# Readout of the state space stage in four terms, its skip term as a matmul, and a new order of the work around it

## The edit

- GpSimd only makes the products with cosine (`qc`) and sine (`qs`) of each quad, two buffers of each; the subtract and the add are gone. PE's readout takes four terms instead of two: real weights on the cosine part, imaginary weights on the sine and cosine parts, and a negated copy of the real weights, which ScalarE makes.
- The skip term is a matmul with a diagonal matrix `d_diag`, loaded from memory (128 x 640), in place of an operation of VectorE and the buffer `ypre`; gelu reads PSUM.
- VectorE makes all five chunks of angles first, and its sums over q and k and their normalizing stand between the recurrences. The first half of the output weights is made in two parts around recurrence 1.
- PE's order of projections, drives and readouts is new. q and k are turned in pairs of chunks, in banks 1, 0, 1; the scores use banks 4 to 7, 0 and 1 and come ahead of the last readout.

```diff
@@ sync
-            sp.dma_start(d_bglu[:, :, :], A["d_bglu"]).then_inc(ld_c, 16)
+            sp.dma_start(d_diag, A["d_diag"]).then_inc(ld_att, 16)
+            sp.dma_start(b_glu[:, :], A["b_glu"]).then_inc(ld_att, 16)
@@ tensor, turn_qk and scores
-                for j in range(3):
-                    if j == 0:
-                        pe.wait_ge(qkv_copied, 5)
-                    elif j == 1:
-                        pe.wait_ge(ypre_ready, 4)
+                for j in range(QCH):
+                    if j < 2:
+                        pe.wait_ge(qkv_copied, 5 + j)
                     else:
-                        pe.wait_ge(z_ready, QUADS)
...
                 if hh == 0:
-                    pe.wait_ge(qkT_copied, 6)
+                    pe.wait_ge(z_ready, QUADS)
+                pe.wait_ge(qkT_copied, 2 * (hh // 2) + 2)
@@ tensor, readout
                 if a == 0:
-                    pe.wait_ge(c0_ready, 1)
+                    pe.wait_ge(ld_att, 64)
+                    pe.wait_ge(direct_ready, 1)
+                if a >= 2:
+                    pe.wait_ge(gelu_ready, a - 1)
+                pe.matmul(y[:, 0:SEQ], d_diag[:, a, :], u_hop[:, a].rearrange("p s t -> p (s t)"), start=True, stop=False)
+                pe.matmul(y[:, HOPS:2 * HOPS], direct[:, a, :], u_hop[:, a, 1, :], start=False, stop=False)
+                if a == 0:
                     pe.wait_ge(c_ready, 1)
+                    pe.wait_ge(minus_ready, 2)
                 pe.wait_ge(q_ready, a + 1)
-                if a >= 2:
-                    pe.wait_ge(ypre_ready, a - 1)
+                terms = ((0, qc[a % 2], 0), (2, qs[a % 2], 1), (1, qs[a % 2], 0), (1, qc[a % 2], 1))
                 for hop in range(2):
-                    for part in range(2):
+                    weights = out_c[hop] + [minus_c[hop]]
+                    for n, (w, q, part) in enumerate(terms):
                         for x in range(4):
...
@@ tensor, order
             project_u(3)
-            drive(1)
             project_u(4)
             project_qkv(0, 0)
             project_qkv(0, 1)
-            direct_terms()
             project_qkv(1, 0)
-            readout(0)
+            drive(1)
             project_qkv(1, 1)
-            drive(2)
             project_qkv(2, 0)
             project_qkv(2, 1)
-            readout(1)
-            drive(3)
             project_qkv(3, 0)
             project_qkv(3, 1)
             project_qkv(4, 0)
+            drive(2)
+            project_qkv(4, 1)
+            direct_terms()
+            project_qkv(5, 0)
+            project_qkv(5, 1)
+            readout(0)
+            drive(3)
+            readout(1)
             readout(2)
             drive(4)
-            project_qkv(4, 1)
-            project_qkv(5, 0)
+            turn_qk()
             readout(3)
-            turn_qk()
-            project_qkv(5, 1)
-            readout(4)
             for hh in range(HEADS):
                 scores(hh)
+            readout(4)
@@ vector, order
-            angle(0)
-            angle(1)
+            for c in range(QUADS):
+                angle(c)
             factor()
-            angle(2)
             recurrence(0)
-            first_c()
+            first_c(0)
             recurrence(1)
-            angle(3)
+            first_c(1)
             recurrence(2)
-            skip_added(0)
-            angle(4)
+            qk_squares()
             recurrence(3)
-            skip_added(1)
+            qk_normed()
             recurrence(4)
-            skip_added(2)
-            qk_squares()
-            skip_added(3)
-            qk_normed()
-            skip_added(4)
             score_added()
@@ scalar
             def gelu(c):
-                act.wait_ge(ypre_ready, c + 1)
+                act.wait_ge(y_done, c + 1)
...
+            def negated(hop, ready, count):
+                act.wait_ge(ready, count)
+                act.activation(minus_c[hop], out_c[hop][0], ACT.Copy, scale=-1.0).then_inc(minus_ready, 1)
@@ gpsimd
                 pool.wait_ge(z_ready, a + 1)
-                pool.tensor_tensor(qc, z, rot[0], ALU.mult)
-                pool.tensor_tensor(qs, z, rot[1], ALU.mult)
-                pool.drain()
                 if a >= 2:
                     pool.wait_ge(y_done, a - 1)
-                pool.tensor_tensor(x[:, :, 0, :], qc[:, :, 0, :], qs[:, :, 1, :], ALU.subtract)
-                pool.tensor_tensor(x[:, :, 1, :], qs[:, :, 0, :], qc[:, :, 1, :], ALU.add).then_inc(q_ready, 1)
-                pool.drain()
+                pool.tensor_tensor(qc[a % 2], z, rot[0], ALU.mult)
+                pool.tensor_tensor(qs[a % 2], z, rot[1], ALU.mult).then_inc(q_ready, 1)
```

More of the change, by code:

```diff
@@ L77, in build @@
         conv_taps = sb("conv_taps", [P, KD, 3])
-        d_bglu = sb("d_bglu", [P, 2, CHW])
+        b_glu = sb("b_glu", [P, CHW])
         qk_gain = sb("qk_gain", [P, 2])
@@ L104, in build @@
         zz = [quad(5120 + 1024 * b) for b in range(2)]
-        xx = [quad(7168), quad(12832)]
-        qc, qs = quad(10272), quad(11552)
+        qc, qs = [quad(7168), quad(10272)], [quad(12832), quad(11552)]
         alpha = scr[:, 8192:8352].rearrange("p (i a) -> p i a", i=PAIRS)
@@ L112, in build @@
         v_tmp = [by_pair(11552 + 640 * j) for j in range(2)]
-        c_tmp = [by_pair(6144), ring[:, 2, 3072:3712].rearrange("p (i j) -> p i j", i=PAIRS)]
+        c_tmp = [keep[:, 6144 + 640 * j:6784 + 640 * j].rearrange("p (i j) -> p i j", i=PAIRS) for j in range(2)]
+        minus_c = ssm_bt
         p_tmp = [by_pair(12832 + 640 * j) for j in range(2)]
@@ L118, in build @@
                  [by_pair(16032), by_pair(16672)]]
-        ypre = scr[:, 17408:17920].rearrange("p (b t) -> p b t", b=2)
-        att_s = scr[:, 17920:18176]
+        d_diag = scr[:, 17312:17952].rearrange("p (a n) -> p a n", a=CHW)
+        att_s = scr[:, 17952:18176]
         qkv = scr[:, 18176:20480].rearrange("p (t w c) -> p t w c", t=NT, w=3)
@@ L186, in build @@
                                                       sem("q_ready"), sem("y_done"))
-        ypre_ready, gelu_ready = sem("ypre_ready"), sem("gelu_ready")
+        minus_ready, gelu_ready = sem("minus_ready"), sem("gelu_ready")
         qk_squared = sem("qk_squared")
@@ L653, in project_qkv @@
                     last.then_inc(qkv_done, 1)
-            TURN_BANK = (1, 3, 4)
-            SCORE_BANK = (4, 5, 6, 7, 1, 3)
+            TURN_BANK = (1, 0, 1)
+            SCORE_BANK = (4, 5, 6, 7, 0, 1)
             def turn_qk():
                 pe.wait_ge(qk_ready, 1)
-                for j in range(3):
-                    if j == 0:
-                        pe.wait_ge(qkv_copied, 5)
-                    elif j == 1:
-                        pe.wait_ge(ypre_ready, 4)
-                    else:
-                        pe.wait_ge(z_ready, QUADS)
-                    for half in range(2):
-                        ch = 2 * j + half
+                for j in range(QCH):
+                    if j < 2:
+                        pe.wait_ge(qkv_copied, 5 + j)
+                    else:
+                        pe.wait_ge(qkT_copied, 2)
+                    for w3 in range(2):
                         for t in range(NT):
-                            last = pe.transpose(bank[TURN_BANK[j]][:, (2 * half + t) * P:(2 * half + t + 1) * P],
-                                                qkv[:, t, ch // 3, (ch % 3) * P:(ch % 3 + 1) * P], ident)
+                            last = pe.transpose(bank[TURN_BANK[j]][:, (2 * w3 + t) * P:(2 * w3 + t + 1) * P],
+                                                qkv[:, t, w3, j * P:(j + 1) * P], ident)
                     last.then_inc(qkT_done, 1)
@@ L715, in direct_terms @@
             def direct_terms():
-                pe.wait_ge(c0_ready, 1)
+                pe.wait_ge(c0_ready, 2)
                 for i in range(PAIRS):
@@ L728, in readout @@
                 if a == 0:
-                    pe.wait_ge(c0_ready, 1)
+                    pe.wait_ge(ld_att, 64)
[5 more added lines that the diff above has]
+                if a == 0:
                     pe.wait_ge(c_ready, 1)
+                    pe.wait_ge(minus_ready, 2)
                 pe.wait_ge(q_ready, a + 1)
-                if a >= 2:
-                    pe.wait_ge(ypre_ready, a - 1)
+                terms = ((0, qc[a % 2], 0), (2, qs[a % 2], 1), (1, qs[a % 2], 0), (1, qc[a % 2], 1))
                 for hop in range(2):
-                    for part in range(2):
+                    weights = out_c[hop] + [minus_c[hop]]
+                    for n, (w, q, part) in enumerate(terms):
                         for x in range(4):
                             r = 32 * x
[L738 to L743, removed]
+                            last = pe.matmul(y[r:r + 32, hop * HOPS:(hop + 1) * HOPS], weights[w][:, 4 * a + x, :],
+                                             q[:, x, part, :], start=False, stop=(hop == 1 and n == 3))
+                last.then_inc(y_done, 1)
             project_u(0)
@@ L784, in _ @@
```

(77 more changed lines are left out.)

## What the kernel has to compute

```python
# state space part (u: 640 of the projected columns)
lam_bar = exp(lam * step)
b_bar   = (lam_bar - 1) / lam * B
states  = associative_scan(a = lam_bar, b = b_bar @ u)        # complex
y = real(C @ states) + d_skip * u
y = gelu(y)
y = y * sigmoid(y @ w_glu + b_glu)

# attention part
q = rms_norm(q, q_norm) * 64 ** -0.5
k = rms_norm(k, k_norm)
s = q @ k.T + bias           # three dilated patterns in one bias
o = softmax(s) @ v
# then: concat(y, o) @ w_out, residual, and 32 experts by a two-level router
```

## Where the time went without the edit

| what | value |
|---|---|
| median of three runs | 1181.73 us |
| the profiled execution's own time | 1180.95 us |
| its span in the trace | 1178.9 us |
| PE busy | 892.6 us, 76% |
| DMA read from memory | 437.60 MB, 372 GB/s over the span |
| granted clock of TensorE, 30 to 34 us / 34 to 36 / 36 to 38 / 38 to 40 | 1.00 / 0.73 / 0.50 / 0.91 |
| the same, 82 to 86 us / 86 to 90 / 90 to 92 / 92 to 94 / 94 to 96 | 1.00 / 0.52 / 0.50 / 0.76 / 1.00 |
| idle time of PE, 30 to 34 us and 82 to 90 us | 2.92 us and 6.71 us |
| VectorE begins to add the scores to the bias | 97.62 us |
| the exponentials begin / end on ScalarE | 103.49 / 108.87 us |
| VectorE begins to scale the probabilities | 109.19 us |
| last line of the chain before the queue's waits fill it | 195.12 us |

### Profiler output for the unedited kernel

How to read it: one execution, slowest core, us unless ns; L and a number is a source line. 1 busy time by engine, 2 the same in 40 slices (tenths; PEclk the granted TensorE clock), 3 DMA queues, 4 the chain that set the end, 5 groups by cost and what they waited for, 6 DMA issues and landing times.

```text
span 1178.9 us, 20612 instructions
## 1 busy us (share of the span) xinstructions
PE 892.6 (76%) x9332; PEld 541.2 (46%) x9332; DVE 212.9 (18%) x488; ACT 142.9 (12%) x331; POOL 55.1 (5%) x35
## 2 busy tenths in 40 slices
PE   8878989676666666665689999978766568667675
PEld 6646566343333333332358865644433334334333
DVE  7994231000000000000022225100000000000000
ACT  5235021000000000000020002100000000000001
POOL 3770000000000000000000000000000000000000
PEclk9998999897988888888799999988889886987878
DMA  9336679999999999999999544999999999999997
GB/s 351 126 144 281 289 294 420 424 420 424 422 424 420 423 423 423 424 422 423 420 387 389 228 190 167 394 422 421 422 424 422 421 422 422 423 424 422 422 423 290
DMA packets 62509, 440.07 MB, mean 373 GB/s; under 512 B 6480, under 2 KB 8528, under 8 KB 21584
## 3 DMA queue, kind: packets, MB, share of 16 engines
q1 hardware_dynamic: 62416, 438.67, 90.1%
HBM read 437.60 MB, written 1.05 MB: 372 GB/s over the span
## 4 chain that ended last, share of the span: by engine, by line
SPq 59%; PE 21%; DMA 9%; DVE 2%; issue 1%; ACT 1%; DVEq 0%
SPq L317 48%; SPq L324 10%; DMA ring<-in_w_expert_up 8%; PE psum L845 6%; PE psum L516 3%; PE psum L468 2%; DMA ring<-in_w_in_conv 2%; PE psum L560 1%; PE psum L500 1%; PE psum L822 1%; PE psum L862 1%; PE psum L536 1%; PE psum L458 1%; ACT stage L1527 0%; DVE ring L1280 0%
## 5 line engine op out<-in xcount | busy, mean ns | idle before, releaser
L516 PE MATMUL psum<-ring,keep 128*32 128x256 f32 x4096 | 325.2, 474 | 242.8 <-issue 122.7
L516 PEld LDWEIGHTS psum<-ring,keep 128*32 128x32 f32 x4096 | 156.4, 131 | 399.2 <-issue 206.5
L1022 DVE TENSOR_TENSOR stage<-stage,psum 128x128 f32<-128x128 f32 x64 | 18.4, 288 | 757.1 <-ACT stage L1399 757.1
L560 PE MATMUL psum<-ring,keep 128*32 128x256 f32 x1536 | 92.8, 382 | 1.3 <-ACT keep L1404 1.3
L845 PE MATMUL psum<-keep,ring 128*128 128x256 f32 x384 | 83.7, 380 | 4.1 <-DMA ring<-in_w_in_conv 2.5
L1399 ACT ACTIVATE stage<-psum 128x128 f32<-128x128 f32 x64 | 17.7, 277 | 561.6 <-PE psum L516 561.6
L845 PEld LDWEIGHTS psum<-keep,ring 128*128 128x128 f32 x384 | 72.7, 190 | 14.7 <-DMA ring<-in_w_in_conv 3.1
L536 PE MATMUL psum<-stage,keep 32*128 32x256 f32 x1024 | 75.8, 411 | 1.0 <-ACT stage L1410 1.0
L500 PEld LDWEIGHTS psum<-keep 128*128 128x128 f32 x512 | 61.5, 197 | 15.5 <-issue 15.5
L500 PE MATMUL psum<-keep 128*128 128x128 f32 x512 | 67.2, 286 | 0.7 <-DVE keep L1004 0.7
L560 PEld LDWEIGHTS psum<-ring,keep 128*32 128x32 f32 x1536 | 45.4, 109 | 41.4 <-issue 17.0
(11 more groups left out here) (226 smaller groups left out, 591.6 us busy)
## 6 DMA issues: line engine op xcount, KB each, us to landing
ring<-in_w_expert_gate SPq DMA_DIRECT2D x128, 1024.0 KB, 30.4
ring<-in_w_expert_up SPq DMA_DIRECT2D x128, 1024.0 KB, 31.2
ring<-in_w_expert_down SPq DMA_DIRECT2D x48, 2048.0 KB, 32.0
stage<-in_w_expert_down SPq DMA_DIRECT2D x14, 2048.0 KB, 31.9
ring<-in_w_in_conv SPq DMA_DIRECT2D x6, 2048.0 KB, 20.6
ring<-in_w_in_even SPq DMA_DIRECT2D x2, 2048.0 KB, 13.4
ring<-in_w_out_even SPq DMA_DIRECT2D x2, 2048.0 KB, 10.1
stage<-in_w_expert_down SPq DMA_DIRECT2D x8, 512.0 KB, 24.9
```

The lines of the kernel that those rows point to most:

```text
L516: last = pe.matmul(bank[0][c * CAP:(c + 1) * CAP, 0:256], x[:, k, :], both[:, k, :, c * P:(c + 1) * P], start=(k == 0), stop=(k == KD - 1))
L560: last = pe.matmul(bank[3][c * CAP:(c + 1) * CAP, 0:256], turned[b][:, f * CAP:(f + 1) * CAP], d[:, f * D + c * 256:f * D + c * 256 + 256] ...
```

## A guess before measuring

Expert weight loading, gapless after about 236 us, makes the end follow the earlier stages; PE, then VectorE, then the gate's matmuls put the transposes at 110.4 us, 1.5 us earlier: 1181.7 becomes 1180.2 us, range 1175.5 to 1184.5.

## Measured

Run time stayed within half a per cent, down by 0.31%.

| | before | after |
|---|---|---|
| median of 16 runs | 1182.87 us (1180.19 to 1189.4) | 1179.38 us (1176.87 to 1181.95) |
| the profiled execution's own time | 1180.95 us | 1179.52 us |
| its span in the trace | 1178.9 us | 1177.7 us |
| PE busy | 892.6 us | 899.6 us |
| VectorE busy / GpSimd busy | 212.9 / 55.1 us | 206.6 / 39.2 us |

The ratio of after to before is 0.9969, 95% interval 0.9959 to 0.998: the kernel is faster by 0.31%, which is 3.7 us of 1182.87 (2.4 to 4.8).

The account below looks back on a forecast made before the run.

Parts of the forecast that it names:

- the end moves by what moves the front: Whole kernel: after about 236 us the queue loads expert weights without a gap, so earlier stages set the end.
- PE's sum: TensorE from 31.0 us to drive(3): projections, drives, direct terms and readout(0) sum to 74 us, where drive(3) came at 63.
- the last states ready at 92: VectorE from 74 us: recurrence 6.4, normalizing 4.9, recurrence 6.4, so last states at about 92 us against 81.6 before.
- its early idle time goes away: PE: the idle time before 34.1 us, followed by half clock for 34.9 to 38 us, goes away.
- The normalizing of q and k: VectorE, between two recurrences after 74 us: put at 4.9 us.
- the last readout ends near 99 us: readout(4), before the gate's matmuls: GpSimd needs two products, about 4.7 us, without 4.0 for subtract and add; before 96.7.
- the forecast 1.5 us: Transposes of the probabilities start at about 110.4 us, 1.5 us earlier; all of it comes off 1181.7 us.
- The failed step: Transposes of the probabilities: said to run at a clock that no gap has lowered, with no time given for it.
- the times within 0.2%: Whole kernel's time: chance 0.42 of within 0.2%, beside 0.39 faster and 0.19 slower by over 0.2%.
- The feared way to a slower kernel: PE waits for GpSimd before the last readout, clock halves, 4 us of gate work take 8: 1184.1 us.

## Looking back

### Why the prediction was right in its direction and too small in its size

The main cause: before the change TensorE (PE) waited 1.95 us for the softmax ahead of the transposes of the probabilities, and the granted clock fell behind that wait; after it, PE runs from the gate's matmuls into the transposes without a wait, 1.5 us earlier and at full clock. The transposes need both branches that end ahead of them, the state space branch (last readout, then 11.06 us of gate matmuls) and the softmax branch. Before, the gate ended at 109.9 us and the probabilities were ready at 111.8; after, at 110.4 and 109.5. The change holds the first branch nearly in place while the second moves 2.3 us ahead. In the traces this was worth 2.57 us where the first expert begins, of which 1.49 are the earlier start.

That two parts of the change are needed for it is shown. With only the scores put behind the last readout again, the transposes began 5.7 us later and the kernel was at 1.0012 of the time before (0.9999 to 1.0026); with only GpSimd's subtract and add and the two-term readout put back, 4.4 us later and 1.0008 (0.9992 to 1.0024). Each of these gives back the whole 0.31%. The scores put ahead of the last readout in the kernel before gained nothing (1.0002, 0.9988 to 1.0016), but there the softmax did not end earlier, as the last skip term held up the maximum. What the new order of VectorE's work and of the projections is worth by itself was not tested.

- Claim: the end moves by what moves the front. It held: the first expert's gate and up matmuls began 2.57 us earlier, and the convolution's projections of the second layer 2.5 us. Over the kernels the ratio follows the start of those gate and up matmuls, within the intervals: 165.1 us with the scores put last and 1.0012, 162.5 with the gap of the kernel before filled and 0.9997, 160.3 with the skip term back on VectorE and 0.9976, 159.6 with the router's idle time filled and 0.9961. From there to the end took 1017.1 to 1017.3 us in six of the eight traces; the one of the kernel before, with 1015.9, is an exception, so that the two spans differ by 1.2 us only. The 3.7 us of the 16 runs (2.4 to 4.8) hold the 2.57 of the front.
- Claim: PE's sum has the drive of the fourth quad (of five; four of the 20 pairs of groups each) done at 74 us, and the last states ready at 92. Measured 73.1 and 92.7. PE was 1.0 us quicker, mostly in the q, k, v projections: 31.5 us where the sum had six times 5.4. That its early idle time goes away was right: the projection of a chunk behind it took 5.15 us before, in part at the lowered clock, and about 3.6 after. The normalizing of q and k was mis-sized: put at 4.9 us, it took 6.4. Its two products took 3.88 us where they had taken 2.89, and its small scaling 2.18 instead of 1.63. The rows show why the products took so long: one of them took 0.94 us with GpSimd idle, and the other, which began beside a product of GpSimd, 3.01; with the subtract and add back they took 3.01 and 2.01. The one of 3.01 us ended 0.8 us after GpSimd's product had (85.1 against 84.3 us). The Trainium skill, page "Trainium Architecture — The Big Picture", section "What this means for kernel authors", says that VectorE and GpSimd share a pair of ports to the on-chip memory as an exclusive lock. These rows agree with it.
- Claim: the last readout ends near 99 us, the gate at 110.3, the probabilities are ready at 109.5, the transposes start at 110.4. Measured: 99.4, 110.4, 109.5 and 110.4. This step carried the forecast 1.5 us, and it held. A part of the closeness is luck: the last states came 0.7 us later than forecast (92.7), while from them to the end of the readout took 6.7 us where the forecast left 7.
- The failed step: the clock was named ("at a clock that no gap has lowered") and entered the sum at zero. In the two traces it was worth 2.50 us: with 1.95 us of idle time ahead of them the transposes and the products with v had a granted clock of 0.50 from 114 to 120 us and took 8.02 us; with none, 1.00 and 5.52. Part came back as a new loss, since the clock fell at the first expert instead, whose gather took 5.44 us for 3.81. So 1.5 + 2.5 + 0.2 - 1.6 = 2.6 us, where the sum had 1.5.
- How much of that term stays in the time depends on a later fall. With two useless matmuls in the gap and all else as before, the output projection began 2.3 us earlier, but the clock fell between 150 and 158 us, and the ratio was 0.9997 (0.9984 to 1.0011). With the skip term back on VectorE the transposes began as late as before (111.81 us) but without a wait, no fall followed up to the first expert, the output projection began 2.57 us earlier, and the ratio was 0.9976 (0.9961 to 0.9991). Of the seven traces with a full clock at the transposes six have a fall between 150 and 162 us, the changed kernel's too; the stretch from the output projection to the first gate and up took 42.9 us without one and 43.2 to 44.9 with one. So the clock can pay and can be lost again within 40 us; its share of the 3.7 us stays open.
- The forecast of 1.5 us is 0.13%, which lies among the times within 0.2% that were given the chance of 0.42; the outcome, 0.31%, lies where 0.39 was given. That the forecast 1180.2 us is so near the measured 1179.38 is in part luck: it was reckoned from 1181.7 us, and the 16 runs put the kernel before at 1182.87.
- The feared way to a slower kernel, a wait for GpSimd ahead of the last readout that lowers the clock under the gate, did not happen with 1.55 us of idle time (the clock stayed at 1.00, the gate took 11.06 us). It did happen with 4.19 us, when GpSimd's subtract and add were back, but cost less than the 4 us put on it: the gate took 12.44 us, 1.4 more, and the readout of 32 passes 1.93 us for 1.08. The four-term readout therefore buys more than the 2.5 us of GpSimd's two operations, which no term of the sum had.
- The skip term as a diagonal matrix is a side matter: with it back on VectorE the ratio was 0.9976 (0.9961 to 0.9991), not to be told from 0.9969, though the transposes came 1.4 us later in the trace.

### What to carry to other kernels

Where two branches meet, write down when each ends; shortening one moves the meeting by at most the distance to the other, and undoing either part of a two-part change can take away all of its gain, as it did here (1.0012 and 1.0008 against 0.9969). When the order of PE's work changes, list its idle times with the granted clock behind each and price the work that follows at either clock, here 8.0 against 5.5 us for the same products. A gap that is filled may only hand the fall on to later work (2.3 us saved, 0.5 left 45 us later), so look at the whole stage before the saving is counted. Compare more than two traces before a difference of a microsecond is read from their ends: here the rest behind the first expert was 1.3 us shorter in the trace before than in most others.

### What the runs showed of the hardware

- How idle time and the fall of the clock go together is loose. Behind 1.95 us of idle time (the kernel before, at the transposes) and 2.37 us (the last readout, with the skip term back on VectorE) the clock fell to 0.50; behind 1.61 us (the scores put last), 1.55 us (the last readout of the changed kernel) and 1.10 us (the kernel before with the scores first) it stayed at 1.00. The same router with the same gaps of 0.78, 0.35 and 1.05 us was followed by a clock of 0.50 at 156 us in the changed kernel and by 1.00 in the kernel before and in the one with the skip term on VectorE. With the router's idle time filled the clock still fell to 0.50 at 152 us, with gaps of only 0.78 and 0.35 us in the 20 us ahead. The Trainium skill, page "TensorE: Matmul & The Clock Gate", section "HAM oscillation — how this bites in real kernels", describes waits between bursts of matmuls after which each burst starts cold. With GpSimd's subtract and add back, the rows from 98 to 104 us agree: behind 4.19 us of idle time the readout and the first gate matmuls ran at 0.50. The fall at 152 us came with hardly a wait.
- A wait ahead of a short group costs twice. After 4.19 us of idle time 32 matmul passes took 1.93 us, as long as 64 passes at full clock (1.96).
- The same VectorE product on 128 x 768 elements took 0.94 us with GpSimd idle, 2.01 when it began beside GpSimd's subtract, and 3.01 when it began beside a product of GpSimd.
